# Order and pacing of weight loads in a hybrid decoder block: ten w_ada pieces in flight, three of eight summed by TensorE, MLP loads one by one

**Profile.** One profiled execution on the slowest core, in us unless ns is written; L12 is line 12 of the kernel. 1 busy time (PEld: TensorE's weight loads), 2 busy tenths in 40 slices (PEclk: granted clock), 3 DMA queues, 4 the chain that ended last, 5 costly groups with the idle time before them and its releaser, 6 DMA issues.

```text
span 2494.8 us, 36529 instructions; the slowest of 8 cores (2479.1 to 2494.8 us)
## 1 busy us (share of the span) xinstructions
PE 2388.4 (96%) x12224; PEld 1164.3 (47%) x12224; DVE 1089.8 (44%) x1570; ACT 807.4 (32%) x1381; POOL 188.2 (8%) x314
## 2 busy tenths in 40 slices
PE   3799889999999999999999998999999999999998
PEld 2445445555554444444444443444444444444444
DVE  4233367575665345353453534433333333333342
ACT  2455345565644131331313223322121312222131
POOL 0000000000004211212111111100000000000000
PEclk9899989999999999999999999999999999999999
DMA  8766663564635665656655558661011020201001
GB/s 234 227 215 215 152 153 66 105 104 91 111 122 143 203 200 197 201 193 211 190 203 183 201 183 199 173 221 68 35 51 51 34 77 9 85 18 68 36 33 51
DMA packets 76020, 331.21 MB, mean 133 GB/s; under 512 B 8640, under 2 KB 22080, under 8 KB 65600
## 3 DMA queue, kind: packets, MB, share of 16 engines
q1 hardware_dynamic: 70800, 286.94, 33.0%
q0 software_dynamic: 5040, 41.95, 11.6%
HBM read 308.93 MB, written 83.89 MB: 157 GB/s over the span
## 4 chain that ended last, share of the span: by engine, by line
PE 89%; DMA 5%; DVE 2%; ACT 2%; issue 1%; SPq 0%; DVEq 0%; ACTq 0%
PE ps L243 88%; DMA big<-wgb 2%; DMA big<-x 2%; ACT big L264 1%; DMA big<-wa 1%; DVE big L277 1%; PE ps L247 1%; DMA vd<-big 1%; DVE big L272 1%; DVE big L267 0%; SPq L287 0%; DVE big L281 0%; DVEq L174 0%; DVE big L361 0%; ACT L264 0%
## 5 line engine op out<-in xcount | busy, mean ns | idle before, releaser
L243 PE MATMUL ps<-big 128*128 128x512 bf16 (+3 forms) x11712 | 2359.3, 364 | 62.8 <-DVE big L277 31.0
L243 PEld LDWEIGHTS ps<-big 128*128 128x128 bf16 (+1 forms) x11712 | 1131.0, 100 | 1276.9 <-issue 87.5
L267 DVE TENSOR_TENSOR big<-ps,big 128x512 f32<-128x512 f32 (+3 forms) x965 | 688.8, 729 | 1011.3 <-PE ps L243 593.2
L264 ACT ACTIVATE big<-ps 128x512 f32<-128x512 f32 (+2 forms) x604 | 354.2, 596 | 671.3 <-PE ps L243 487.8
L264 ACT ACTIVATE big<-big 128x512 bf16<-128x512 f32 (+6 forms) x412 | 268.7, 656 | 763.1 <-DVE big L267 695.0
L264 ACT ACTIVATE big<-ps,big 128x512 f32<-128x512 f32 (+1 forms) x248 | 169.2, 736 | 243.3 <-PE ps L243 208.6
L277 DVE SCALAR_TENSOR_TENSOR big<-big 128x512 f32<-128x512 f32 (+3 forms) x198 | 187.1, 951 | 83.2 <-POOL big L272 49.9
L267 POOL TENSOR_TENSOR big<-big 128x512 bf16<-128x512 f32 (+1 forms) x81 | 103.1, 1273 | 1329.8 <-ACT big L264 898.7
L267 DVE TENSOR_TENSOR big<-big 128x512 f32<-128x512 f32 (+3 forms) x155 | 105.7, 682 | 20.6 <-DVE big L267 5.9
L281 DVE CAST big<-ps 128x512 bf16<-128x512 f32 x76 | 51.7, 690 | 141.8 <-PE ps L243 125.3
L272 DVE TENSOR_SCALAR big<-big 128x1024 bf16<-128x1024 f32 (+5 forms) x125 | 58.4, 505 | 109.4 <-ACT big L264 104.5
(11 more groups left out here) (12 smaller groups left out, 14.2 us busy)
## 6 DMA issues: line engine op xcount, KB each, us to landing
big<-wgb SPq DMA_DIRECT2D x64, 896.0 KB, 5.3
big<-wcb SPq DMA_DIRECT2D x64, 768.0 KB, 4.3
big<-x SPq DMA_DIRECT2D x64, 512.0 KB, 6.1
big<-wa SPq DMA_DIRECT2D x16, 1024.0 KB, 5.5
x1s<-big SPq DMA_DIRECT2D x32, 512.0 KB, 3.0
big<-x1s SPq DMA_DIRECT2D x32, 512.0 KB, 3.2
out<-big SPq DMA_DIRECT2D x31, 512.0 KB, 2.6
big<-vd SPq DMA_DIRECT2D x11, 1024.0 KB, 18.9
```

Of the source, the lines that this page charges most:

```text
L243: return self.P.add('pe', lambda E: E.matmul(out, lhsT=lhsT, rhs=rhs, start=start, stop=stop), reads=[lhsT, rhs], writes=[out])
L264: return self.P.add('act', lambda E: E.activation(out=out, in_=in_, func=func, **kw), reads=rd, writes=wr)
L267: return self.P.add(eng, lambda E: E.tensor_tensor(out=out, in0=a, in1=b, op=op), reads=[a, b], writes=[out])
```

**Timings so far.**

| what | value |
|---|---|
| median of 3 runs | 2495.29 us (2493.55 to 2697.09) |
| profiled execution | 2496.35 us |
| its span, slowest core (the cores: 2479.1 to 2494.8) | 2494.8 us |
| TensorE busy (matmul) | 2388.4 us, 96% |
| VectorE / ScalarE / GpSimd busy | 1089.8 / 807.4 / 188.2 us |
| mean DMA rate over the span | 133 GB/s |
| chain that ended last | PE 89%, DMA 5%, DVE 2%, ACT 2% |

**Computes.**

```python
c_act = silu(c)                                   # c: (B, 1024)
mod = c_act @ w_ada + b_ada                       # (B, 6*1024)
shift1, scale1, gate1, shift2, scale2, gate2 = split(mod, 6)
h = rmsnorm(x, g_norm_mix) * (1 + scale1) + shift1
q, k, v, cb, cc, cx, g_a, g_b = split(h @ w_in, ...)
o_attn = ...   # 12 heads in 3 groups: (window, dilation) = (128,1), (512,4), (2048,16), merged by denominators
y_conv = (cb * conv3(cc * cx)) @ w_branch_conv
merged = sigmoid(g_a + ba) * (o_attn @ w_branch_attn) + sigmoid(g_b + bb) * y_conv
x = x + gate1 * (merged @ w_out)
h2 = rmsnorm(x, g_norm_mlp) * (1 + scale2) + shift2
x = x + gate2 * (square(relu(h2 @ w_mlp_in)) @ w_mlp_out)
return rmsnorm(x, g_norm_final)
```

**Patch.** The ring for the first third of `w_ada` grows from six to ten pieces. Of each eight pieces, numbers 2, 5 and 7 are no longer summed by VectorE into `accm`; TensorE multiplies them with the conditioning column directly, and the partial columns are added. The SP loads of x block 1 follow the last piece; the bias tables are loaded in block 2, the second and third value weights after the statistics of block 1. The buffer for the last values of the third group moves. Three late units move from the attention steps into the front, and the rest come at every fourth step, not at every second. In the tail the MLP weights 0 to 3 are loaded at four different places, and the x tiles of block 7 during the gates of block 7.

```diff
-    half_ring = [B.f32(68.5 + 4 * i, 1024) for i in range(6)]
+    half_ring = [B.f32(k + 4 * i, 1024) for k, m in ((68.5, 6), (108.5, 4)) for i in range(m)]
...
-    vlast = [... for k in (124.5, 128.5, 124.5)]
+    vlast = [... for k in (124.5, 128.5, 172.5)]
...
-    for h, k in pieces[:6]:
+    for h, k in pieces[:10]:
         ada_half(h, k)
...
-    b = B.next_bank()
-    pm = B.psf(b)
+    direct = (2, 5, 7)
+    pm = B.psf(B.next_bank())
+
+    def columns(q0, w, rhs):
+        for c in range(8):
+            B.mm(pm[:, q0 + c:q0 + c + 1], w[:, c * 128:(c + 1) * 128], rhs, True, True)
+
     for q, (h, k) in enumerate(pieces):
-        o = sum_half(h, k)
-        if q + 6 < 16:
-            ada_half(*pieces[q + 6])
-        if q == 9:
+        dst, bias = (modc[:, 8:16], C['bcol'][:, 0:8]) if h == 0 else (modc[:, 0:8], C['bcol'][:, 8:16])
+        if k in direct:
+            if k == 7:
+                columns(h * 32, accm[:, h * 1024:(h + 1) * 1024], onesc)
+            c0 = h * 32 + 8 + 8 * direct.index(k)
+            columns(c0, half_ring[q % 10], C['cact'][:, k:k + 1])
+            if k == 7:
+                B.tt('dve', dst, pm[:, h * 32 + 8:h * 32 + 16], bias, ALU.add)
+                for c0 in (h * 32 + 16, h * 32, h * 32 + 24):
+                    B.tt('dve', dst, pm[:, c0:c0 + 8], dst, ALU.add)
+        else:
+            o = sum_half(h, k)
+        if q + 10 < 16:
+            ada_half(*pieces[q + 10])
+        if q == 8:
             C['load_w'](0, after=[o])
             B.dma('pool', wv[0], io['wv'][0], after=[o])
-        if k == 7:
-            for c in range(8):
-                B.mm(pm[:, h * 8 + c:h * 8 + c + 1], accm[...], onesc, True, True)
-            if h == 0:
-                B.tt('dve', modc[:, 8:16], pm[:, 0:8], C['bcol'][:, 0:8], ALU.add)
     load_x(1)
-    C['load_bias'](0)
-    C['load_bias'](1)
-    for p in (1, 2):
-        B.dma('pool', wv[p], io['wv'][p], after=[o])
-    B.tt('dve', modc[:, 0:8], pm[:, 8:16], C['bcol'][:, 8:16], ALU.add)
...
             if t >= 2:
                 B.dma('sp', io['hTd'][t], hT[:, t], wk=[('hTd', t)])
+            if t == 2:
+                C['load_bias'](0)
+                C['load_bias'](1)
             if t == 3:
-                C['load_w'](1)
+                C['load_w'](1, after=[P.ops['pe'][-1]])
             if t == 0:
-                stats(1)
+                o = stats(1)                     # stats now returns its last Square
                 load_x(2)
+                for p in (1, 2):
+                    B.dma('pool', wv[p], io['wv'][p], after=[o])
...
-            if t >= 1 and g == 0 and i == 1:
+            if t >= 1 and (g == 0 and i == 1 or t % 2 == 0 and g == 1 and i == 2):
                 late.pop(0)(B.next_bank)
...
-            if late and pm % 2 == 1:
+            if late and pm % 4 == 1:
                 late.pop(0)(self.fill_bank)
...
             if t == 7:
                 self.load_h2(0)
-                for j in (0, 3, 1, 2):
-                    self.load_w1(j)
...
-                if f == 3:
+                if f == 3 and t < 6:
                     self.cast_next()
-        for i in range(4):
-            self.load_x(7, i)
+                elif f == 3 and t == 6:
+                    self.load_w1(0)
+                elif t == 7 and f in (0, 3, 6):
+                    self.load_w1(f // 3 + 1)
+                if t == 7 and f >= 4:
+                    self.load_x(7, f - 4)
```

More of the change, by code:

```diff
@@ L306, in front @@
     vst = [B.bf16(194.5 + 4 * i, 2048).rearrange('p (j i e) -> p j i e', j=4, i=4) for i in range(3)]
-    vlast = [B.bf16(k, 2048).rearrange('p (j i e) -> p j i e', j=4, i=4) for k in (124.5, 128.5, 124.5)]
+    vlast = [B.bf16(k, 2048).rearrange('p (j i e) -> p j i e', j=4, i=4) for k in (124.5, 128.5, 172.5)]
     id32 = B.f32(206.5, 128)
@@ L330, in ada_half @@
     def ada_half(h, k):
-        B.dma('sp', half_ring[(h * 8 + k) % 6], io['wa1'][h, k])
+        B.dma('sp', half_ring[(h * 8 + k) % 10], io['wa1'][h, k])
     def sum_half(h, k):
         hs = slice(h * 1024, (h + 1) * 1024)
-        w, c = half_ring[(h * 8 + k) % 6], C['cact'][:, k:k + 1]
+        w, c = half_ring[(h * 8 + k) % 10], C['cact'][:, k:k + 1]
         if k == 0:
@@ L357, in stats @@
         for i in range(4):
-            B.act(junk, tiles[i], AF.Square, accum=st[:, i:i + 1])
+            o = B.act(junk, tiles[i], AF.Square, accum=st[:, i:i + 1])
         B.ts('dve', st[:, 0:4], st[:, 0:4], 1.0 / D, EPS, ALU.mult, ALU.add)
@@ L364, in stats @@
             B.ts('dve', xn[i], tiles[i], st[:, 8 + i:9 + i], None, ALU.mult)
+        return o
     def flip(t, kp):
@@ L384, in front @@
         flip(0, kp)
-    b = B.next_bank()
-    pm = B.psf(b)
-    for q, (h, k) in enumerate(pieces):
-        o = sum_half(h, k)
-        if q + 6 < 16:
-            ada_half(*pieces[q + 6])
-        if q == 9:
+    direct = (2, 5, 7)
[3 more added lines that the diff above has]
+            B.mm(pm[:, q0 + c:q0 + c + 1], w[:, c * 128:(c + 1) * 128], rhs, True, True)
+    for q, (h, k) in enumerate(pieces):
+        dst, bias = (modc[:, 8:16], C['bcol'][:, 0:8]) if h == 0 else (modc[:, 0:8], C['bcol'][:, 8:16])
[13 more added lines that the diff above has]
+        if q == 8:
             C['load_w'](0, after=[o])
             B.dma('pool', wv[0], io['wv'][0], after=[o])
-        if k == 7:
-            for c in range(8):
-                B.mm(pm[:, h * 8 + c:h * 8 + c + 1], accm[:, (h * 8 + c) * 128:(h * 8 + c + 1) * 128], onesc,
-                     True, True)
-            if h == 0:
-                B.tt('dve', modc[:, 8:16], pm[:, 0:8], C['bcol'][:, 0:8], ALU.add)
-    load_x(1)
-    C['load_bias'](0)
-    C['load_bias'](1)
-    for p in (1, 2):
-        B.dma('pool', wv[p], io['wv'][p], after=[o])
-    B.tt('dve', modc[:, 0:8], pm[:, 8:16], C['bcol'][:, 8:16], ALU.add)
+    load_x(1)
     B.stt('dve', modc[:, 0:8], modc[:, 0:8], 1.0, C['gcol'][:, 0:8], ALU.add, ALU.mult)
```

**Outcome.** The edit saved 1.6% of the run time.

| | kernel before | changed kernel |
|---|---|---|
| median | 2496.31 us | 2456.31 us |
| ratio, with 95% interval | 1 | 0.9843 [0.9824, 0.9862] |
| profiled execution, its time | 2496.35 us | 2454.72 us |
| span of its slowest core | 2494.8 us (core 0) | 2453.1 us (core 4) |
| span of core 0 | 2494.8 us | 2452.3 us |

The kernel is 40.0 us faster (2496.31 - 2456.31), 1.6%. The rows ahead of the prediction are of core 0, so core 0 is read here too; its span fell by 42.5 us.

The account below looks back on a forecast made before the run. TensorE, busy 96% of the span, bounds the kernel, so only its 106 us of idle can go. 12 + 9.5 + 9 + 9 = 39.5, plus about 2 for the clock, about 41 us: 2454 us, range 2438 to 2473.

Parts of the forecast that it names:

- Front: Start of the second row block: x asked for some 8 us earlier, other loads behind it; 16 us less 4, 12 us.
- Earlier first matmuls: Front: ten pieces in flight and a shorter VectorE sum start the first wide matmuls perhaps 6 us before 53.26.
- Late value weight: Front: a deferred value weight may now come late; 4 us subtracted from the 16 us gain.
- Store out of the shared buffer: End of the projections: the last value tile's 9.54 us wait for a store goes with its own buffer; 9.5 us.
- Attention: TensorE's 10.23 us wait behind a conditioning piece mostly goes, as units move forward or come half as often; 9 us.
- Gate weight: Last gate block: 9.75 us wait for a gate weight held up by four MLP weights nearly all goes; 9 us.
- Clock: After a gap matmuls run slower, 261 ns against 224 ns each behind the first gap; about 2 us more gained.
- The way to the other side: Late value weights and MLP columns waiting, 15 us each, nothing from attention: near 2494 us, 2500 with worse collision; no own chance.

**Why the prediction was right, and where it was not.**

The forecast was 2454 us, 41 us under the time before, and the kernel takes 2456.31 us, 40.0 us less, ratio 0.9843 [0.9824, 0.9862]. **The main cause is that four waits of TensorE of about 10 us each are gone, every one a wait that a transfer ended: for the x tiles of block 1, for a store out of a shared buffer, for a conditioning piece, and for a gate weight.** Each was made to come back, or taken away, by itself: with the shared buffer put back the kernel is 12.2 us slower (ratio 0.9892), with four MLP weights loaded together 12.7 us slower (0.9894), with the late units crowded again the attention takes 16 us longer, and with ten pieces in flight as the only change to the kernel before, the wait for x (12.90 us) is gone (of 10.6 to 12.9 us by core, one core keeps 2.6 us). That the sum came out so close is luck, because two errors cancel: the three later gaps, with the clock behind them, were worth more than forecast, and 7 us were lost at a place that the forecast did not have.

- **Front, forecast 12 us.** 9.1 us by the last transposes of block 2: the second block (block 1) starts 12.3 us earlier, forecast 16, and 3.1 us are lost again, forecast 4. That x would arrive sooner was right, the reason was half wrong. The forecast gave it to the earlier request and to the deferred value weights and bias tables. With these loads put back where they were, the transposes of block 1 still start at 65.9 to 68.0 us (before: 72.7 to 80.4) and the kernel is no slower (2455.14 us). The earlier request is what counts: with ten slots instead of six the last piece of `w_ada` is asked for at 29.2 us and not at 37.8, and x right behind it; and with this alone changed in the kernel before, block 1 starts at 62.7 to 65.6 us.
- **Earlier first matmuls, forecast 6 us.** They did not come: 53.29 us against 53.26 us. The step that failed is "ten pieces in flight and a shorter VectorE sum": the forecast took VectorE's part away and did not price TensorE's. TensorE now multiplies three of each eight pieces itself, column by column, and that takes it 13.8 us for each half, 0.43 us a matmul, at the lower level of its clock (0.51 from 26 to 53 us on core 1); at full clock the same matmul takes 0.22 us. With all sums back on VectorE the first wide matmuls start at 50.46 us and the kernel takes 2456.66 us, the same.
- **Late value weight, forecast -4 us.** The size was about right, the mechanism another: TensorE does not wait for a value weight. With the deferred weights beside it a store of values takes 16.02 us, the SP queue stands behind it, and the conditioning piece behind that comes late to VectorE, which then frees TensorE late: a wait of 1.53 us near 97 us on core 0 and 3.65 us on core 3, the longest. With these loads put back, the queue goes on after 6.7 to 8.6 us and not after 14.3 to 16.6, no core waits there, and the 3.1 us that core 0 loses from block 1 to block 2 are not lost (46.09 us as in the kernel before, 49.22 in the changed one).
- **Store out of the shared buffer, forecast 9.5 us.** Mechanism right. From the last transposes of block 7 to the first step of the attention 14.9 us were gained. Of these 3.7 are a late unit that moved ahead of it (with the late units alone put back this stretch takes 66.50 us and not 62.81); the rest, 11.2 us, is the gap of 9.54 us and the lower clock behind it. With the old buffer alone put back the kernel is 12.2 us slower.
- **Attention, forecast 9 us.** Mechanism right, too small: 15.6 us. The gap was 10.23 us; behind it the granted clock was 0.50 for 10 us.
- **Gate weight, forecast 9 us.** 12.0 us on core 0, gap 9.75 us and clock 0.74 for the next 10 us.
- **Clock, forecast 2 us for all.** The mis-sized term, and taken from the wrong place: 48 matmuls that took 12.53 us, said to stand behind the first gap. They start at 53.26 us, ahead of the 12.90 us gap, and are slow up to 57 us (0.42 us each, then 0.22) because TensorE is at its lower clock until then; in the changed kernel the same 48 still take 12.62 us, so nothing of this came back. What did come back lies behind the three later gaps, about 1.7, 5.4 and 2.3 us (gained time less the gap: 11.2 - 9.54, 15.6 - 10.23, 12.0 - 9.75), 9 us in all.
- **Missing from the forecast: 7 us lost at the end of attention.** Moving a late unit into the front moved the PSUM bank counter by three, so the first gate groups asked for banks 4, 5 and 6, two of which the last conv units still held. TensorE waits 4.37 us for VectorE, and the clock is 0.77 over the 15 us around it. With the counter alone moved on by five, the wait is gone, the stretch to the tail's first transposes takes 133.25 us and not 140.62, and the kernel takes 2451.06 us.
- **The way to the other side**, late value weights and late MLP weights of 15 us each, did not happen: the first cost some 3 us on core 0, and in the MLP nothing changed (42.5 us ahead at its start and at its end).

Left open: with the shared buffer put back the traced cores wait only 5.0 to 6.9 us and lose 6.6 to 10.9 us around it, and the kernel is 12.2 us slower, where the ratio alone has an interval of 7.5 us to either side and that of the changed kernel adds 4.7; how much of the 12.2 is the buffer is known only within that. With ten pieces alone the gain of the whole kernel is not known either: its executions lie 13 us under and up to 10 us over the kernel before.

**What to carry to other kernels.**

A wait that a transfer ends is worth the gap and the slower clock behind it; here three gaps of 9.5 to 10.2 us were worth 11 to 16 us each. Look first at what keeps a load from being asked for (a ring that is too short, a buffer shared with a store) and only then at what competes with it; a load that is put off to make room competes with whatever it now stands beside. And when work is moved past a round-robin counter, of banks or buffers, check what the counter stands at where the next stage begins: the stage that pays may be 500 us away and hold none of the moved work.

**What the runs showed of the hardware that was not expected.**

- An f32 matmul with a single moving column leaves two records and costs 0.22 us at full clock (16 records 0.112 us apart near 242 us in the changed kernel, for 8 matmuls), as much as a bf16 one with 512 columns (0.22 us, 296 in 64.05 us). In the front, at the lower level of the clock, it costs 0.43 us (64 records in 13.8 us for 32 matmuls). A piece of 128x1024 f32, eight such columns, is 3.4 us on TensorE there; on VectorE a piece starts every 1.46 us (22.94 to 24.40 us in the kernel before).
- On core 1 of the changed kernel the granted clock is 0.51 from 26 to 53 us, although TensorE is busy for 23.56 of these 27 us with matmuls of one column. Where a trace's clock records start late, as on core 0 at 57 us, the windows show 1.00 all the same, and only the time of a known matmul tells (0.42 us before 57 us, 0.22 behind it).
- A wait of 4.37 us is enough for the granted clock to fall: 0.77 in the 15 us around it, 1.00 in the same place without the wait.
- Beside casting loads a plain load of 896 KB took 23.26 us, its median is 5.3 us: the two queues moved 494 and 450 packets in 30 us, but the casting ones took 84.6% of the DMA engines' time.
